# First attention of a three-block model: one head batch's exponentials move ahead of four weight splits and of the first copies, one division ahead of four splits

## Chip, cores and metric

The kernel runs on one core of a Trainium2 chip. The metric is the device time of one execution in microseconds, the median of the runs shown. Engines: PE is TensorE, ACT is ScalarE, DVE is VectorE, POOL is GpSimd, SP is SyncE. Line numbers (L752) are those of the kernel before; the changed kernel has the same ones up to the edit and one more behind it.

## The reference

Three residual blocks over 256 tokens of width 1024, batch 1, float32. The first has a sliding-window attention, the second a gated spatial unit, each followed by a convolutional gated feed-forward layer; the third runs a state-space mixer beside a second attention, and an MLP. The change touches the first attention alone:

```python
qkv = h @ w_qkv + b_qkv                                # 16 query heads, 4 key/value heads of 64
scores = einsum("bnqgrd,bnkgd->bngrqk", q, kb) * 64 ** -0.5 - slopes * dist   # 2 blocks of 128
m = maximum(max(scores), sink)
p = exp(scores - m)
probs = p / (sum(p) + exp(sink - m))
out = einsum("bngrqk,bnkgd->bnqgrd", probs, vb)
return out.reshape(B, S, Q_DIM) @ w_o + b_o
```

The first block of 128 tokens sees only itself, the second sees both, so a head has 128 and 256 score columns, 384 in all.

## The kernel before

**Weights.** All weights come as 336 units of 128 x 1024 floats, one after the other through a ring of six slots: SP loads a unit (L1751), ACT rounds it into a high half (`hi_of`, L143), DVE writes the remainder as a low half (`lo_of`, L148), PE multiplies high by high, high by low and low by high. `hi_to(act, n)` and `lo_to(dve, n)` put the splits of all units up to n at that point of the engine's program. A unit's slot is loaded again once its low half is written. N_QKV1 is 0 and N_WO1 is 12: units 0 to 11 are the first attention's projections to Q, K and V, 12 to 19 its output projection, and 20 is the first of the feed-forward layer.

**Order.** Nothing is scheduled at run time: each engine has a program written out by hand and takes it in order, waiting on semaphores. So what stands behind a waiting instruction on its engine waits with it.

**The first attention** treats 16 heads in four batches of four (g = 0 to 3; head h is 4 g + r):

- PE, `scores` (L694): the score products of a batch.
- DVE, `maxima(g)`: adds the distance term and writes the scores to the SBUF buffer `A_S[g % 3]` (L788, four), reduces the maxima (L792, two) and forms three small statistics (L799, L801, L802). Three buffers serve four batches, so `maxima(3)` overwrites batch 0 and waits until its heads 0 to 3 are transposed (`turned`).
- ACT, `exponentials(g)`: waits for the fifth statistic, one small exponential (L742), then two per head (L747). With a list of heads it does those alone; the wait and L742 come with head 0.
- DVE, `divide(g)`: adds the sums (L807), inverts (L812) and scales the first block (L769); POOL scales the second block (L769).
- PE, `turn(h)`: three transposes of a head (L707) into one of two PSUM banks; ACT, `copy(h)`: copies them to SBUF (L752); a bank is free again when its copy is done. PE, `values(h)`: twelve products with V for a pair of heads (L723).
- ACT, `high(g)`, and DVE, `low(g)`: the high half (L758) and the low half (L818) of a batch's output; PE, `wo1(k)` (L207): twelve products per unit of the output projection, the first ones once batch 0's low half is there.

PE transposes heads 0 and 1 first, and then for each pair of heads h, h + 1: from h = 6 on a projection unit, the transposes of heads h + 2 and h + 3, the values of h and h + 1. Behind the projection lie the residual update (L399 hands over the accumulators) and the feed-forward layer.

Of the kernel before, what the change touches and what calls it, by code (L numbers as in the profile page):

```python
# [20 lines left out]
HEADS, KV_HEADS, DH = 16, 4, 64  # L21
# [58 lines left out]
def build(nc, w, x_in, cols_in, misc_in, tables_in, rows_in, ws_in, wdt_in, out):  # L80
# [57 lines left out]
    def hi_of(act, n, i=0):  # L138
        s = n % RING
        act.wait_ge(raw_loaded[s], 16 * (n // RING + 1) + 16 * i)  # L140
        if n >= RING:
            act.wait_ge(unit_used, n - RING + 1 + RING * i)
        act.activation(w_hi[:, s, :], raw[:, s, :], ACT.Copy).then_inc(hi_done, 1)  # L143

    def lo_of(dve, n, i=0):
        s = n % RING
        dve.wait_ge(hi_done, n + 1 + RING * i)
        dve.tensor_tensor(w_lo[:, s, :], raw[:, s, :], w_hi[:, s, :].bitcast(F32),  # L148
                          ALU.subtract).then_inc(lo_done, 1)
# [3 lines left out]
    def hi_to(act, n):  # L153
        while act_at[0] <= min(n, UNITS - 1):
            hi_of(act, act_at[0])
            act_at[0] += 1

    def lo_to(dve, n):
        while dve_at[0] <= min(n, UNITS - 1):
            lo_of(dve, dve_at[0])  # L160
            dve_at[0] += 1
# [487 lines left out]
    def qk1_dve(dve, j):  # L649

        dve.wait_ge(unit_used, N_QKV1 + j + 1)
        is_k, g = j % (1 + REP) == 0, j // (1 + REP)
        dst = A_K[:, g, :] if is_k else A_Q[:, j - 1 - g, :]
        dve.tensor_scalar(dst, ps[:, qk_bank(j), 0:SEQ], cols[:, C_BQK + j:C_BQK + j + 1],
                          1.0 if is_k else DH ** -0.5, ALU.add, ALU.mult).then_inc(at1.qk, 1)

    def v1_dve(dve):
        dve.wait_ge(unit_used, N_QKV1 + QKT + 2)
        for tt in range(TT):
            dve.tensor_tensor(A_V[:, tt, :], ps[:, 6 + tt, 0:256], misc[:, M_BV:M_BV + 256],  # L660
                              ALU.add).then_inc(at1.v, 1)
# [72 lines left out]
    def attn_act(act, q, first):  # L734
        seen, at, width = attn_plan(first)

        def exponentials(g, heads=range(REP)):
            if heads[0] == 0:
                act.wait_ge(q.stat, 5 * g + 5)
                if g >= 2:  # L740
                    act.wait_ge(q.den, 2 * g - 3)
                act.activation(stq[:, g % 2, 3, :], stq[:, g % 2, 2, :], ACT.Exp).then_inc(q.exp, 1)  # L742
            for r in heads:
                for b in range(TT):
                    s = A_S[:, g % 3, r, at[b]:at[b] + P * len(seen[b])]
                    k = b * REP + r
                    act.activation(s, s, ACT.Exp, bias=stq[:, g % 2, 1, k:k + 1],  # L747
                                   accum_out=stq[:, g % 2, 4, k:k + 1]).then_inc(q.exp, 1)

        def copy(h):  # L750
            act.wait_ge(q.turned, h + 1)
            act.activation(A_PT[:, h % 4, 0:width], ps[:, 4 + h % 2, 0:width],  # L752
                           ACT.Copy).then_inc(q.copied, 1)

        def high(g):
            act.wait_ge(q.out, REP * (g + 1))
            t = KT + 2 * g
            act.activation(a_hi[:, t:t + 2, :].rearrange("p a b -> p (a b)"), ps[:, 6 + g % 2, :],  # L758
                           ACT.Copy).then_inc(q.hi, 1)

        return AttnAct(exponentials, copy, high)
# [103 lines left out]
    def attn1_act(act):  # L865
        at = attn_act(act, at1, True)
        hi_to(act, N_QKV1 + 10)
        at.exponentials(0)
        hi_to(act, N_QKV1 + 13)
        at.exponentials(1)  # L870
        hi_to(act, N_WO1 + RING - 1)
        for g in range(KV_HEADS):
            for r in range(REP):
                at.copy(REP * g + r)
                if r and g + 2 < KV_HEADS:
                    at.exponentials(g + 2, ([0], [1], [2, 3])[r - 1])
            at.high(g)

    def attn1_dve(dve):
        at = attn_dve(dve, at1, True, M_SINK1)  # L880
        for j in range(5):
            lo_to(dve, N_QKV1 + j + 5)
            qk1_dve(dve, j)
        lo_to(dve, N_QKV1 + 10)
        dve.wait_ge(early_loaded, 32)
        at.maxima(0)
        qk1_dve(dve, 5)
        qk1_dve(dve, 6)
        at.maxima(1)
        qk1_dve(dve, 7)  # L890
        lo_to(dve, N_QKV1 + 12)
        at.divide(0)
        qk1_dve(dve, 8)
        qk1_dve(dve, 9)
        lo_to(dve, N_QKV1 + 13)
        at.maxima(2)
        v1_dve(dve)
        at.divide(1)
        lo_to(dve, N_WO1)
        at.maxima(3)  # L900
        at.divide(2)
        at.low(0)
        lo_to(dve, N_WO1 + RING - 1)
        at.low(1)
        at.divide(3)
        at.low(2)
        at.low(3)

# [831 lines left out]
    with nc.Block() as block:  # L1740
# [58 lines left out]
        def _(act):  # L1799
# [8 lines left out]
            act.dma_start(misc[:, 0:M_BS], misc_in[:, 0:M_BS].to_broadcast([P, M_BS])).then_inc(early_loaded, 16)  # L1808
            hi_to(act, 5)
            attn1_act(act)  # L1810
            act.wait_ge(late_loaded, 64)
            act.activation(wdt_hi[:], wdt[:], ACT.Copy).then_inc(d_sem.w_hi, 1)
# [18 lines left out]
        @block.vector  # L1831
        def _(dve):
            norm_dve(dve, first, 8)
            scale_dve(dve, first, 8, x)
            lo_to(dve, 1)
            dve.wait_ge(cols_loaded, 16)
            halves_dve(dve, first, 0)
            attn1_dve(dve)
            dve.wait_ge(d_sem.w_hi, 1)
            dve.tensor_tensor(wdt_lo[:], wdt[:], wdt_hi[:].bitcast(F32), ALU.subtract).then_inc(d_sem.w_lo, 1)  # L1840
            lo_to(dve, N_FFN0 + 1)
            update_dve(dve, updates[0], 1, 1, 0)
            dve.wait_ge(pad_ready, 2)
            ffn_dve(dve, ffn[0], N_FFN0, 0)
            update_dve(dve, updates[1], 2, 2)
            sgu_dve(dve)
            update_dve(dve, updates[2], 3, 3)
            ffn_dve(dve, ffn[1], N_FFN1, 1)
            scaled_update_dve(dve, updates[3], 4, 4)
            mixer_in_dve(dve, at2)  # L1850
            lo_to(dve, N_Z + 5)
            ssd_dve(dve)
            attn2_dve(dve)
            lo_to(dve, N_MLP + 1)
            update_dve(dve, updates[4], 5, 5)
            mlp_dve(dve)
            last_update_dve(dve, updates[5], 6)
# [143 lines left out]
```

## Time and profile before

| | us |
|---|---|
| median of 3 runs | 1163.38 (1161.98 to 1163.70) |
| profiled execution, its own time | 1163.95 |
| its span, first to last instruction | 1162.2 |
| PE busy / DVE busy / ACT busy / POOL busy in the span | 1095.3 / 812.7 / 615.8 / 125.0 |
| mean granted TensorE clock | 0.982 of full |

The page lists engines, slices of the span and the chain of work that ended last, followed back from the end. The timelines list instructions of one engine with their start, length and the idle time ahead of them, and what ended it; a row with "x4" merges four neighbours, and its length runs from the first start to the last end. The windows give each engine's busy time in a stretch, and the clock that the throttle granted to PE, as a share of 2.4 GHz.

### The profile page before, as it was taken

What the parts mean: (1) busy time and instruction counts of PE and PEld (TensorE: products, weight loads), DVE (VectorE), ACT (ScalarE), POOL (GpSimd) and SP (SyncE); (2) the same over time, 40 slices, a digit from 0 to 9 for tenths busy, and PEclk for the clock granted to TensorE, in tenths of its full rate; (3) what the DMA queues carried; (4) which work ended last, traced back from release to release, by engine and by line L of the source; (5) the groups of instructions that cost most, each with busy time, mean ns of one, the idle gap of its engine ahead of it and who ended that gap; (6) DMA issues with size and microseconds to landing.
All of it is one profiled execution on the core that took longest, in us unless ns stands there. A gap on an engine that the chain in (4) does not pass through costs nothing.

```text
span 1162.2 us, 20626 instructions
## 1 busy us (share of the span) xinstructions
PE 1095.3 (94%) x7260; PEld 991.2 (85%) x7260; DVE 812.7 (70%) x1272; ACT 615.8 (53%) x1059; POOL 125.0 (11%) x139
## 2 busy tenths in 40 slices
PE   7997999999999999989999998999788898999997
PEld 7877999999789997779999997999676687999996
DVE  6757877776744567868777777688978657666664
ACT  6665444444756747655444446455338746444442
POOL 0230111111010012201111110000512200000000
PEclk9999999999999999999999999899899999999999
DMA  9254565655555654425655652445001263665540
GB/s 334 90 186 159 186 198 185 196 188 171 189 179 161 204 175 162 156 97 181 199 187 192 192 189 90 164 149 178 18 1 37 91 223 106 203 191 182 191 152 37
DMA packets 51381, 185.08 MB, mean 159 GB/s; under 512 B 5728, under 2 KB 6240, under 8 KB 51328
## 3 DMA queue, kind: packets, MB, share of 16 engines
q1 hardware_dynamic: 49248, 178.28, 47.2%
q0 software_dynamic: 1504, 5.44, 1.4%
q8 instruction: 35, 0.57, 0.2%
q10 hardware_dynamic: 576, 0.64, 0.2%
q14 instruction: 18, 0.15, 0.0%
HBM read 183.28 MB, written 1.05 MB: 159 GB/s over the span
## 4 chain that ended last, share of the span: by engine, by line
PE 83%; DVE 9%; ACT 5%; issue 2%; DMA 0%; DVEq 0%; SPq 0%; ACTq 0%
PE ps L207 25%; PE ps L165 17%; PE ps L166 17%; PE ps L167 17%; DVE w_lo L148 2%; DVE arena L1516 2%; DVE x L422 1%; PE ps L694 1%; DVE arena L415 1%; PE ps L723 1%; ACT arena L747 1%; DVE a_lo L387 1%; PE ps L707 1%; ACT arena L364 1%; PE ps L1398 1%
## 5 line engine op out<-in xcount | busy, mean ns | idle before, releaser
L148 DVE TENSOR_TENSOR w_lo<-raw,w_hi 128x1024 fp32r<-128x1024 f32 x336 | 420.6, 1260 | 148.2 <-ACT w_hi L143 147.9
L143 ACT ACTIVATE w_hi<-raw 128x1024 fp32r<-128x1024 f32 x336 | 348.2, 1056 | 171.1 <-PE ps L167 106.2
L165 PE MATMUL ps<-a_hi,w_hi 128*128 128x256 f32 x1408 | 402.4, 286 | 5.2 <-DVE a_lo L387 4.7
L166 PE MATMUL ps<-a_lo,w_hi 128*128 128x256 f32 x1408 | 400.4, 284 | 0.0
L167 PE MATMUL ps<-a_hi,w_lo 128*128 128x256 f32 x1408 | 400.3, 284 | 0.0
L165 PEld LDWEIGHTS ps<-a_hi,w_hi 128*128 128x128 f32 x1408 | 271.9, 193 | 9.3 <-issue 5.8
L166 PEld LDWEIGHTS ps<-a_lo,w_hi 128*128 128x128 f32 x1408 | 272.1, 193 | 2.5
L167 PEld LDWEIGHTS ps<-a_hi,w_lo 128*128 128x128 f32 x1408 | 271.9, 193 | 0.0
L207 PE MATMUL ps<-w_hi,a_hi 128*128 128x512 f32 x496 | 157.8, 399 | 7.3 <-DVE a_lo L1142 3.0
L207 PE MATMUL ps<-w_lo,a_hi 128*128 128x512 f32 x496 | 153.6, 391 | 0.0
L207 PE MATMUL ps<-w_hi,a_lo 128*128 128x512 f32 x496 | 153.4, 390 | 0.0
L207 PEld LDWEIGHTS ps<-w_lo,a_hi 128*128 128x128 f32 x496 | 93.2, 188 | 20.5
L207 PEld LDWEIGHTS ps<-w_hi,a_lo 128*128 128x128 f32 x496 | 93.2, 188 | 20.1
L207 PEld LDWEIGHTS ps<-w_hi,a_hi 128*128 128x128 f32 x496 | 86.0, 189 | 23.6 <-DVE w_lo L148 4.6
L572 POOL TENSOR_TENSOR arena<-arena 128x256 f32<-128x256 f32 x44 | 47.1, 1071 | 314.1 <-ACT arena L559 314.1
L559 ACT ACTIVATE arena<-arena 128x256 f32<-128x256 f32 x44 | 18.4, 418 | 99.2 <-DVE arena L599 99.2
L165 PE MATMUL ps<-w_hi,a_hi 128*128 128x512 f32 (+1 forms) x160 | 60.5, 378 | 1.4 <-DVE a_lo L387 0.9
L564 ACT ACTIVATE a_hi<-arena 128x256 fp32r<-128x256 f32 x44 | 18.4, 417 | 77.8 <-DVE arena L605 76.1
L166 PE MATMUL ps<-w_lo,a_hi 128*128 128x512 f32 (+1 forms) x160 | 59.0, 369 | 0.0
L167 PE MATMUL ps<-w_hi,a_lo 128*128 128x512 f32 (+1 forms) x160 | 59.0, 369 | 0.0
L599 DVE SCALAR_TENSOR_TENSOR arena<-pad,cols,arena 128x256 f32<-128x256 f32 x88 | 42.7, 485 | 10.2 <-DVE arena L595 0.3
L165 PEld LDWEIGHTS ps<-w_hi,a_hi 128*128 128x128 f32 x160 | 30.2, 189 | 8.6 <-issue 2.9
(186 smaller groups left out, 1081.8 us busy)
## 6 DMA issues: line engine op xcount, KB each, us to landing
raw<-in_w SPq DMA_DIRECT2D x336, 512.0 KB, 4.2
row<-in_rows POOLq DMA_DIRECT2D x7, 512.0 KB, 3.9
x<-in_x SPq DMA_DIRECT2D x2, 512.0 KB, 4.6
out<-x SPq DMA_DIRECT2D x4, 256.0 KB, 2.0
misc<-in_misc POOLq DMA_DIRECT2D x1, 512.0 KB, 6.9
arena<-in_ws POOLq DMA_DIRECT2D x1, 512.0 KB, 9.8
tab<-in_tables POOLq DMA_DIRECT2D x1, 320.0 KB, 3.3
tab<-in_tables POOLq DMA_DIRECT2D x1, 256.0 KB, 3.5
```

The source lines that it names most:

```text
L143: act.activation(w_hi[:, s, :], raw[:, s, :], ACT.Copy).then_inc(hi_done, 1)
L148: dve.tensor_tensor(w_lo[:, s, :], raw[:, s, :], w_hi[:, s, :].bitcast(F32), ALU.subtract).then_inc(lo_done, 1)
L165: pe.matmul(o, l_hi, r_hi, start=first, stop=False)
L166: pe.matmul(o, l_hi, r_lo, start=False, stop=False)
L167: return pe.matmul(o, l_lo, r_hi, start=False, stop=last)
L207: mm = pe.matmul(ps[:, 2 * tt + c, :], a[:, slot, t], b[:, s, c * 512:(c + 1) * 512], start=f, stop=z)
L364: act.activation(junk[:, :], ybuf[:, tt, :] if bias else acc[tt], ACT.Square, accum_out=st[:, tt:tt + 1]).then_inc(u.sum, 1)
L559: act.activation(F_GL[:, b, :], F_CV[:, b, :], ACT.Gelu_apprx_tanh).then_inc(f.gelu, 1)
L564: act.activation(a_hi[:, f_slot(t), :], F_PR[:, b, :], ACT.Copy).then_inc(f.hi, 1)
L572: pool.tensor_tensor(F_GR[:, b, :], F_GL[:, b, :], ROW, ALU.mult).then_inc(f.scaled, 1)
L599: dve.scalar_tensor_tensor(F_CV[:, b, :], pad[:, b, k:k + SEQ], col(k), F_CV[:, b, :], ALU.mult, ALU.add).then_inc(f.conv, 1)
L1516: ins = dve.scalar_tensor_tensor(e, e, dts[:, V_DT, t:t + 1], S_CB[:, k % 2, d, :], ALU.mult, ALU.mult)
```

## The change

On ACT, `exponentials(2)` is moved as a whole: before, it stood in pieces between the copies of batch 0 (behind copies 1, 2 and 3); now it stands directly behind `exponentials(1)` and ahead of the splits of units 14 to 17. Into its old place between the copies of batch 0 come the pieces of `exponentials(3)`, which before stood between the copies of batch 1. On DVE, `divide(3)` goes from behind `low(1)` to ahead of the splits of units 14 to 17. No instruction is added or taken away.

```diff
@@ attn1_act
         at.exponentials(0)
         hi_to(act, N_QKV1 + 13)
         at.exponentials(1)
+        at.exponentials(2)
         hi_to(act, N_WO1 + RING - 1)
         for g in range(KV_HEADS):
             for r in range(REP):
                 at.copy(REP * g + r)
-                if r and g + 2 < KV_HEADS:
-                    at.exponentials(g + 2, ([0], [1], [2, 3])[r - 1])
+                if g == 0 and r:
+                    at.exponentials(3, ([0], [1], [2, 3])[r - 1])
             at.high(g)
@@ attn1_dve
         at.maxima(3)
         at.divide(2)
         at.low(0)
+        at.divide(3)
         lo_to(dve, N_WO1 + RING - 1)
         at.low(1)
-        at.divide(3)
         at.low(2)
         at.low(3)
```

On ACT, from the end of batch 1's exponentials to the copy of head 2, before the change: the splits (L143) and two copies (L752) come first, then the small exponential of batch 2 (L742) and its head 0 (L747, two).

```order
L747 ACTIVATE arena,stq<-arena,stq 128x256
L143 ACTIVATE w_hi<-raw 128x1024 x4
L752 ACTIVATE arena<-ps 128x384 x2
L742 ACTIVATE stq<-stq 128x8
L747 ACTIVATE arena,stq<-arena,stq 128x128
L747 ACTIVATE arena,stq<-arena,stq 128x256
L752 ACTIVATE arena<-ps 128x384
```

The same stretch with the change; its first L742 is batch 2's, its second batch 3's.

```order
L742 ACTIVATE stq<-stq 128x8
L747 ACTIVATE arena,stq<-arena,stq 128x128
...
L143 ACTIVATE w_hi<-raw 128x1024 x4
L752 ACTIVATE arena<-ps 128x384 x2
L742 ACTIVATE stq<-stq 128x8
L747 ACTIVATE arena,stq<-arena,stq 128x128
L747 ACTIVATE arena,stq<-arena,stq 128x256
L752 ACTIVATE arena<-ps 128x384
```

So batch 2's nine exponentials (L742 and eight L747) stand ahead of the four splits, and what stands between copies 1 and 2 is batch 3's head 0.

On DVE, around the splits of units 14 to 17 (L148 x4), as one piece of the difference:

```order
 L769 TENSOR_TENSOR arena<-arena,stq 128x4x128
 L818 TENSOR_TENSOR a_lo<-ps,a_hi 128x512
+L807 TENSOR_TENSOR stq<-stq 128x8
+L812 RECIPROCAL stq<-stq 128x8
+L769 TENSOR_TENSOR arena<-arena,stq 128x4x128
 L148 TENSOR_TENSOR w_lo<-raw,w_hi 128x1024 x4
-L818 TENSOR_TENSOR a_lo<-ps,a_hi 128x512
-L807 TENSOR_TENSOR stq<-stq 128x8
-L812 RECIPROCAL stq<-stq 128x8
-L769 TENSOR_TENSOR arena<-arena,stq 128x4x128
-L818 TENSOR_TENSOR a_lo<-ps,a_hi 128x512 x2
```

The division of batch 3 (L807, L812, L769) now comes ahead of those splits; the low half of batch 1 (L818) stays behind them.

## Rows read from the trace of the kernel before

**Rows 1.** The page's first line.

```profile
span 1162.2 us, 20626 instructions
```

**Rows 2.** The page's part 4, shares of the chain by engine.

```profile
PE 83%; DVE 9%; ACT 5%; issue 2%; DMA 0%; DVEq 0%; SPq 0%; ACTq 0%
```

**Rows 3.** Chain of waits around the first attention: start us, us, what.

```profile
58.27 1.54 ACT arena L747 x7
...
62.72 2.95 PE ps L207 x12
```

**Rows 4.** PE's timeline there: start us, us, engine, line, out<-in, count [idle before <-releaser].

```profile
55.45 0.90 PE L707 MATMUL ps<-tab,arena 128*128 128x128 f32 x6 [0.34 <-ACT arena L752]
...
58.42 0.52 PE L707 MATMUL ps<-tab,arena 128*128 128x128 f32 x3 [0.72 <-ACT arena L752]
...
61.02 0.90 PE L707 MATMUL ps<-tab,arena 128*128 128x128 f32 x6 [1.27 <-ACT arena L752]
...
74.36 0.82 PE L707 MATMUL ps<-tab,arena 128*128 128x128 f32 x6
```

**Rows 5.** ACT's timeline there.

```profile
40.64 0.19 ACT L742 ACTIVATE stq<-stq 128x8 f32<-128x8 f32 x1
...
44.25 2.23 ACT L143 ACTIVATE w_hi<-raw 128x1024 fp32r<-128x1024 f32 x2
...
54.81 0.87 ACT L752 ACTIVATE arena<-ps 128x384 f32<-128x384 f32 x2 [0.87 <-PE ps L707]
55.57 0.21 ACT L742 ACTIVATE stq<-stq 128x8 f32<-128x8 f32 x1
...
59.91 0.58 ACT L758 ACTIVATE a_hi<-ps 128x512 fp32r<-128x512 f32 x1
...
61.13 0.22 ACT L742 ACTIVATE stq<-stq 128x8 f32<-128x8 f32 x1
...
81.95 3.90 ACT L143 ACTIVATE w_hi<-raw 128x1024 fp32r<-128x1024 f32 x4
```

**Rows 6.** DVE's timeline there.

```profile
51.01 0.16 DVE L802 TENSOR_TENSOR stq<-misc,stq 128x8 f32<-128x8 f32 x1
...
56.39 1.95 DVE L788 SCALAR_TENSOR_TENSOR arena<-tab,ps 128x384 f32<-128x384 f32 x4 [1.76 <-PE ps L707]
...
60.50 0.16 DVE L802 TENSOR_TENSOR stq<-misc,stq 128x8 f32<-128x8 f32 x1
...
61.62 0.68 DVE L818 TENSOR_TENSOR a_lo<-ps,a_hi 128x512 fp32r<-128x512 f32 x1
62.22 5.72 DVE L148 TENSOR_TENSOR w_lo<-raw,w_hi 128x1024 fp32r<-128x1024 f32 x4
```

**Rows 7.** POOL's timeline there.

```profile
68.93 2.40 POOL L769 TENSOR_TENSOR arena<-arena,stq 128x1024 f32<-128x1024 f32 x1 [5.48 <-DVE stq L812]
```

**Rows 8.** Windows: us, busy PE, PEld, DVE, ACT, POOL (instructions), granted clock, DMA share, GB/s.

```profile
60.00:61.00 1.00, 0.00 (x0) 0.01 (x1) 0.87 (x6) 1.00 (x4) 0.20 (x1) 1.00 0.84 299
92.30:96.60 4.30, 0.00 (x0) 0.00 (x0) 4.01 (x6) 2.49 (x6) 0.59 (x1) 1.00 0.03 11
96.80:100.40 3.60, 3.60 (x19) 3.60 (x20) 1.58 (x3) 0.10 (x1) 0.53 (x1) 0.53 0.51 150
```

**Rows 9.** PE's timeline in the second attention.

```profile
892.92 1.09 PE L723 MATMUL ps<-arena 128*64 128x128 f32 x16
895.62 0.63 PE L707 MATMUL ps<-tab,arena 128*128 128x128 f32 x4 [1.61 <-ACT arena L752]
...
899.33 1.98 PE L723 MATMUL ps<-arena 128*64 128x128 f32 x16
901.24 1.12 PE L707 MATMUL ps<-tab,arena 128*128 128x128 f32 x4
```

**Rows 10.** Windows in the second attention, columns as above.

```profile
899.00:899.50 0.50, 0.50 (x5) 0.17 (x5) 0.47 (x2) 0.50 (x3) 0.00 (x0) 0.50 0.00 0
902.50:903.00 0.50, 0.00 (x0) 0.00 (x0) 0.25 (x1) 0.50 (x3) 0.00 (x0) 1.00 0.00 0
```

## Prediction, made before the change was run

> **What bounds the kernel now.** I read the page first, then the chain of waits around the first attention, then the timelines of TensorE (PE), ScalarE (ACT), VectorE (DVE) and GpSimd (POOL) there, and last the granted clock. The profiled span is 1162.2 us [rows 1], and 83% of the chain that ended last is PE's work [rows 2]: this kernel loses time wherever PE has nothing to do. So the question is what PE waits for between the last score products and the first output projection, and whether the change makes that wait shorter or longer.
>
> In the chain of waits this place is the exception: from 54.81 to 61.0 us ACT stands on it, with copies and, between them, the third batch's exponentials (1.54 us in one piece for most of the last two heads) [rows 3]. PE shows it from its side: it idles 0.34, 0.72 and 1.27 us, together 2.33 us, ahead of three groups of transposes (L707), each time until an ACT copy (L752) [rows 4]. From 62.7 us on, the chain is PE alone: twelve products of the first projection unit in 2.95 us [rows 3], and so on until the accumulators are handed over. Whatever moves the first projection moves everything behind it by as much, since nothing on that chain waits for a clock on the wall or for a DMA.
>
> **The change, part by part.** Batch 0 to 3 are the four groups of four heads.
>
> *1. The first copies wait for batch 2's exponentials and the four weight splits behind them.* ACT's exponentials of a batch may start when DVE has written its statistics. For batch 2 the last of them (L802) starts at 51.01 and takes 0.16 us, so it ends at 51.17 [rows 6]. Until then ACT, which finished batch 1 at 44.25 [rows 5], has nothing ahead of it that it may do: the four splits (L143), of which it did two at 44.25 and the others before the first copy, now stand behind the exponentials, and ACT takes its instructions in order. A batch of exponentials takes 44.25 - 40.64 = 3.61 us [rows 5], so from about 51.2 to 54.8. Then come four splits, 3.90 us for four by the row at 81.95 [rows 5], with nothing to wait for (all four were done before the first copy even so): to 58.7. The first copy, before at 54.81, starts 3.9 us later. Had the splits stayed ahead, it would not have moved at all.
>
> *2. The copies of heads 2 and 3 now wait for batch 3's maxima.* ACT's next work behind copies 0 and 1 is the exponentials of batch 3. Their statistics come from DVE's maxima of batch 3, which overwrite batch 0's scores and so must wait until heads 0 to 3 are transposed: before, L788 waited 1.76 us for PE's L707 [rows 6]. Heads 2 and 3 are transposed behind copies 0 and 1. From the first copy to the start of the maxima it took 56.39 - 54.81 = 1.58 us; the maxima themselves run from 56.39 to the end of L802 at 60.66, 4.27 us [rows 5, 6]. So the maxima start at 60.3 and end at 64.6, and ACT, done with copy 1 at 59.5 (two copies take 0.87), stands still for 5.1 us. Before, it went from the copies to an exponential at 55.57, 0.76 us after the first copy started [rows 5]; now it does so 5.9 us after. This adds 5.1 us, and copies 2 and 3, transposes of heads 4 and 5 and the values of heads 2 and 3 are all queued behind it. No deadlock comes of it: the maxima need only heads 0 to 3 transposed, and those wait for copies 0 and 1.
>
> *3. From there to the projection nothing changes.* Exponentials of heads 0 to 3 with two copies between them, then the batch's high half (L758): 55.57 to 59.91, 4.34 us [rows 5], of the same shapes for batch 3 as for batch 2. From L758 to the first product of the projection: 62.72 - 59.91 = 2.8 us [rows 3, 5]. So the sum at full clock is 3.9 + 5.1 = **9.0 us**, and the first projection starts at about 71.7.
>
> *4. What ACT no longer does later* is the old place of batch 3's exponentials, from 61.13 on [rows 5]. But for the first 1.5 us they lay beside the first projection unit (62.7 to 65.7 [rows 3]), and PE waited for no copy behind them, to 74.36 and beyond [rows 4]: gain 0.
>
> *5. DVE's division of batch 3, ahead of the splits and not behind them.* Before, batch 3 was scaled by POOL from 68.93 for 2.40 us, to 71.33 [rows 7], and the transposes that read it (heads 12 and 13) ran at 74.36 [rows 4]: 3.0 us to spare, so being sooner is worth 0. It now stands at about 70.2, and heads 12 and 13 at 74.36 + 9 = 83.4. The four DVE splits that it is moved ahead of, 5.72 us [rows 6], then run from about 71.2 to 77; the first of them is wanted by the third projection unit, which begins at 74.36 - 2.95 = 71.4 now [rows 3, 4] and at 80.4 with the shift. Also 0. SP's queue loads the next weights as those splits finish, 9 us later than before, as their users are; no DMA is issued by ACT or POOL past which anything moves. If that cover failed, the price would be a part of one split, about 1.2 us.
>
> *6. The clock.* PE now idles from 55.1 (where it did before, 55.45 - 0.34 [rows 4]) to 59.4, 0.64 behind the first copy's start. It transposes heads 2 and 3 and forms the first values, to 61.1, and idles again to 66.1, when the exponentials of one head and copy 2 have followed the maxima. No row of this stretch shows so long an idle time. The nearest: PE does nothing from 92.3 to 96.6, and from 96.8 to 100.4 the granted clock reads 0.50 (1.2 of 2.4 GHz) [rows 8]. In the second attention, where PE also waits for copies (1.61 us ahead of 895.62 [rows 9]), it reads 0.50 at 899 and 1.00 at 902.5, after value products and transposes alone [rows 9, 10]. So a drop is likely at each of the two, of some 3.5 us as in those rows. Its price there: four transposes 1.12 us for 0.63, 0.12 each; sixteen value products 1.98 us for 1.09, 0.056 each [rows 9]. On the path lie the transposes of heads 2 and 3 (six, 0.73), of head 5 (three, 0.37) and the values of heads 2 and 3 (twelve, 0.67): 1.77 us, less the 0.1 by which those values end ahead of ACT's exponentials: 1.6 to 1.7. Bounds: 0 if the clock stays up; if it stays down until the first projection unit is through, six transposes, twelve values (0.73 + 0.67) and 2.95 us for that unit come on top, 6.2 in all. I take **1.6**, since rows 9 and 10 have just this work, and there the clock came back.
>
> *The sum:* the profiled execution took 1163.95 us (its span and 1.75 around it); 9.0 + 1.6 = 10.6 makes 1174.6. It lies 0.57 above the median of the three runs, 1163.38; on that footing 1174.0.
>
> **The rivals.**
> (a) *The clock stays up.* For it: the drop follows some idle times here and not others (at 60 to 61, with PE idle for 1.27 us, it reads 1.00 [rows 4, 8]). Against it: the idle time is as long as the one at 92 to 96 [rows 8], twice. 1163.38 + 9.0 = 1172.4.
> (b) *The clock stays down into the projection.* The two idle times follow each other with 1.6 us of work between. Against it: the return at 902.5 [rows 10]. 1163.38 + 9.0 + 6.2 = 1178.6. The Trainium skill, "TensorE: Matmul & The Clock Gate", section "Part 4: PE-mode transpose", says that transposes do not count as busy TensorE time in the way that other matmuls do, which would keep the clock down for longer. By that rule this rival would be the forecast; rows 9 and 10 speak against it, though the values there are ordinary matmuls.
> (c) *Only the splits count:* ACT finds batch 3's maxima ready, and step 2 falls away. That needs the maxima done by 59.5, and by step 2 they do not start before 60.3; it stays in for what step 2 may have missed. 1163.38 + 3.9 = 1167.3.
> (d) *The other side: not slower.* Batch 2's exponentials fill idle ACT time between 51.2 and 54.8 and leave the chain, on which they stood [rows 3], and the copies follow each other. It decides at one point: the first copy must start no later than 54.81. Even so, the first batch's low half (L818) stands on DVE behind the maxima until 61.62 + 0.68 = 62.30 [rows 6], and the projection needs it, so of the 2.33 us of idle time at most 0.3 comes back: 1163.1. Against it: the order on ACT itself, with four splits between.
> That the change does not do what it says is no rival: the order of instructions shows it.
>
> **How the numbers follow.** Forecast 46%, (a) 24%, (b) 20%, (c) 6%, (d) 4%. 0.2% is 2.3 us, about what a measurement of this kernel can tell from no change. Forecast, (a), (b) and (c) are all slower by more: 0.96; (d) is 0.03 within 0.2% and 0.01 faster. The range runs from (a) to (b), 1172.4 to 1178.6, widened by 2.4 below and 1.4 above, about one such stretch either way, because half-clock stretches further on may fall differently once everything is shifted (3.5 us at half clock cost at most half of that, 1.75): 1170 to 1180. Left out are (c), (d) and the tails.
>
> **What would show it.** In ACT's timeline: L742 of batch 2 at 51.2 after an idle time of some 6.9 us that ends on DVE's L802; four L143 from 54.8; the first L752 at 58.7; a second idle time of 5.1 us that ends on DVE's L802. In PE's: idle times of about 4.2 and 4.9 us before L707, and the first L207 at 71.7 (full clock) to 74. In the windows: a granted clock near 0.50 somewhere between 59 and 70. From the first L207 on, the same spacing as before. The prediction is wrong if the first copy comes at 55, if ACT does not idle between the second and third copy, or if the shift of 9 to 11 us at the first L207 has shrunk when the accumulators are handed over (L399).

## The result and the profile after

| | before | after |
|---|---|---|
| median, six runs each, us | 1163.54 (1161.98 to 1165.92) | 1177.32 (1175.07 to 1180.49) |
| profiled execution, its own time | 1163.95 | 1178.74 |
| its span | 1162.2 | 1177.0 |
| mean granted clock in it | 0.982 | 0.971 |

The ratio is 1.0114, with a 95% interval of 1.0096 to 1.0132: by it, slower by 13.3 us (11.2 to 15.4), where 10.6 had been forecast. The page of after, span and busy time of each engine:

```profile
span 1177.0 us, 20626 instructions
...
PE 1103.4 (94%) x7260; PEld 997.8 (85%) x7260; DVE 815.5 (69%) x1272; ACT 617.2 (52%) x1059; POOL 125.9 (11%) x139
```

Same instructions, and ACT's work is the same to 1.4 us; PE is busy for 8.1 us more, because some of its products ran at half clock. ACT's timeline of after (start us, us, engine, line, out<-in, count, [idle before <-releaser]), against [rows 5]:

```profile
50.96 0.21 ACT L742 ACTIVATE stq<-stq 128x8 f32<-128x8 f32 x1 [6.86 <-DVE stq L802]
...
54.59 3.88 ACT L143 ACTIVATE w_hi<-raw 128x1024 fp32r<-128x1024 f32 x4
58.37 0.84 ACT L752 ACTIVATE arena<-ps 128x384 f32<-128x384 f32 x2
64.84 0.21 ACT L742 ACTIVATE stq<-stq 128x8 f32<-128x8 f32 x1 [5.63 <-DVE stq L802]
...
70.09 0.60 ACT L758 ACTIVATE a_hi<-ps 128x512 fp32r<-128x512 f32 x1 [0.79 <-PE ps L723]
```

Both predicted waits stand here. The first L742 (batch 2's) comes after 6.86 us of idle time; exponentials and four splits follow, and the first copy starts at 58.37. Behind copies 0 and 1 ACT idles 5.63 us for L802, the statistics of batch 3. PE's timeline of the same stretch, against [rows 4]:

```profile
54.00 0.88 PE L707 MATMUL ps<-tab,arena 128*128 128x128 f32 x6
58.98 1.51 PE L707 MATMUL ps<-tab,arena 128*128 128x128 f32 x6 [4.11 <-ACT arena L752]
60.43 1.55 PE L723 MATMUL ps<-arena 128*64 128x128 f32 x12
66.44 0.88 PE L707 MATMUL ps<-tab,arena 128*128 128x128 f32 x3 [4.47 <-ACT arena L752]
67.69 0.88 PE L707 MATMUL ps<-tab,arena 128*128 128x128 f32 x3 [0.37 <-POOL arena L769]
68.49 1.55 PE L723 MATMUL ps<-arena 128*64 128x128 f32 x12
71.21 1.52 PE L707 MATMUL ps<-tab,arena 128*128 128x128 f32 x6 [1.17 <-ACT arena L752]
72.66 1.55 PE L723 MATMUL ps<-arena 128*64 128x128 f32 x12
74.14 1.22 PE L207 MATMUL ps<-w_hi,a_hi 128*128 128x512 f32 x2
```

Two idle times of 4.11 and 4.47 us, near the forecast of 4.2 and 4.9. But from 58.98 on each group takes about 1.7 times as long as its shape does at full clock (six transposes 1.51 us for 0.88 in the first row, three 0.88 for 0.52 in [rows 4]), and so do the first projection products (L207). (The row at 67.69 names POOL; copy 3 ended at 67.54, and POOL's scaling of that batch had ended at 56.1: the name is wrong, the wait is ACT's.) The windows of after say the same of the clock (columns as in [rows 8]: us, busy PE, PEld, DVE, ACT, POOL, granted clock, DMA share, GB/s):

```profile
55.00:60.00 5.00, 1.02 (x5) 1.05 (x6) 0.00 (x0) 4.21 (x6) 4.97 (x8) 0.69 0.45 151
60.00:65.00 5.00, 1.97 (x15) 1.24 (x13) 4.33 (x11) 0.16 (x2) 0.00 (x0) 0.50 0.81 247
65.00:70.00 5.00, 3.19 (x18) 2.16 (x18) 0.81 (x2) 4.30 (x19) 2.39 (x1) 0.50 0.41 166
70.00:75.00 5.00, 3.83 (x22) 3.06 (x21) 4.21 (x5) 2.34 (x5) 3.20 (x2) 0.50 0.00 0
75.00:80.00 5.00, 5.00 (x29) 3.88 (x28) 5.00 (x4) 0.00 (x0) 2.52 (x1) 0.76 0.38 123
```

The clock is at 1.2 GHz from 57 us, while PE still idles, to about 77.4, when the projection has run for 3.3 us. The chain of waits of after, from there to the feed-forward layer (start us, us, what), against [rows 3]:

```profile
74.20 4.48 PE ps L207 x12
...
102.56 1.24 DVE arena L399
...
109.61 3.78 PE ps L237 x16
113.40 0.87 PE ps L343 x4
...
118.09 0.36 PE ps L165
```

The first projection unit takes 4.48 us for 2.95. L399, the hand-over, stood at 89.57 before, so the shift there is 12.99; L343's four at 0.87 were 0.48 before, and the first product of the feed-forward layer (L165) was at 104.58: shift 13.51. From 118 to 122 the clock reads 0.57, a stretch that ran at 1.00 before. At the end the shift is the 14.8 of the spans.

**Where the 14.8 us come from.** Measured from the first transposes (54.00 here, 54.23 before), the first L207 is 11.7 later: the first copy 3.8; from it to batch 3's L742 5.7 (6.47 for 0.76); from there to L758 0.9 (5.25 for 4.34); from L758 to L207 1.3 (4.05 for 2.74). At full clock the 5.7 is 5.1 (a run below shows 5.84 for the 6.47). So the two waits are 3.8 + 5.1 = 8.9 us, and half clock takes 0.6 + 0.9 + 1.3 = 2.8 up to the projection and 1.5 in its first unit; together 13.2, which is the shift of the hand-over measured in the same way. The end is 15.0 later by that measure, so 1.8 more came behind the hand-over, by the stretches just named.

### The profile page after: what moved, and what is told of

Read it like the earlier page. It is cut to its first block, busy times and chain, and to the rows that moved or that the text cites. A ratio compares the mean times of both kernels' runs of the same rounds, so it can differ in the third digit from the quotient of the medians.

```text
span 1177.0 us, 20626 instructions
## 1 busy us (share of the span) xinstructions
PE 1103.4 (94%) x7260; PEld 997.8 (85%) x7260; DVE 815.5 (69%) x1272; ACT 617.2 (52%) x1059; POOL 125.9 (11%) x139
## 4 chain that ended last, share of the span: by engine, by line
PE 82%; DVE 10%; ACT 5%; issue 2%; DMA 0%; DVEq 0%; POOL 0%; SPq 0%; ACTq 0%
PE ps L207 25%; PE ps L165 17%; PE ps L167 17%; PE ps L166 17%; DVE w_lo L148 2%; DVE arena L1517 2%; DVE x L422 1%; PE ps L723 1%; DVE arena L415 1%; PE ps L707 1%; PE ps L694 1%; DVE a_lo L387 1%; ACT arena L747 1%; ACT arena L364 1%; PE ps L1399 1%
## 5 line engine op out<-in xcount | busy, mean ns | idle before, releaser
L148 DVE TENSOR_TENSOR w_lo<-raw,w_hi 128x1024 fp32r<-128x1024 f32 x336 | 422.8, 1267 | 148.7 <-ACT w_hi L143 148.6
L143 ACT ACTIVATE w_hi<-raw 128x1024 fp32r<-128x1024 f32 x336 | 348.5, 1056 | 173.2 <-PE ps L167 108.6
L165 PE MATMUL ps<-a_hi,w_hi 128*128 128x256 f32 x1408 | 402.6, 286 | 4.3 <-DVE a_lo L387 4.3
L165 PEld LDWEIGHTS ps<-a_hi,w_hi 128*128 128x128 f32 x1408 | 272.5, 194 | 8.4 <-issue 5.6
L207 PE MATMUL ps<-w_hi,a_hi 128*128 128x512 f32 x496 | 158.5, 401 | 7.3 <-DVE a_lo L1143 3.0
L207 PE MATMUL ps<-w_lo,a_hi 128*128 128x512 f32 x496 | 153.9, 391 | 0.0
L207 PE MATMUL ps<-w_hi,a_lo 128*128 128x512 f32 x496 | 153.7, 391 | 0.0
L207 PEld LDWEIGHTS ps<-w_lo,a_hi 128*128 128x128 f32 x496 | 93.5, 188 | 20.7
L207 PEld LDWEIGHTS ps<-w_hi,a_lo 128*128 128x128 f32 x496 | 93.4, 188 | 20.2
L207 PEld LDWEIGHTS ps<-w_hi,a_hi 128*128 128x128 f32 x496 | 86.4, 190 | 23.9 <-DVE w_lo L148 4.6
L165 PE MATMUL ps<-w_hi,a_hi 128*128 128x512 f32 (+1 forms) x160 | 60.4, 378 | 1.4 <-DVE a_lo L387 1.0
L165 PEld LDWEIGHTS ps<-w_hi,a_hi 128*128 128x128 f32 x160 | 30.1, 188 | 8.6 <-issue 2.9
```

What stands on the lines that cost most here:

```text
L165: pe.matmul(o, l_hi, r_hi, start=first, stop=False)
L207: mm = pe.matmul(ps[:, 2 * tt + c, :], a[:, slot, t], b[:, s, c * 512:(c + 1) * 512], start=f, stop=z)
```

## The experiments

The theory behind them: ACT's order makes two waits, about 9 us, and what lies over that is the clock that falls in them; the move on DVE costs nothing. Rivals: the DVE part takes a share; the splits alone are to blame; or the time beyond 9 us has nothing to do with the clock. All kernels, with the start of the first L207 and of L399 in the profiled execution, the shift of L399 against before, and the time at half clock, summed from windows of 1 us over the whole span. The first transposes start between 54.0 and 55.0 in these executions, for reasons ahead of them (54.99 in batch 2 alone, 54.76 in the ACT part alone), so the shift is measured from them:

| kernel | median, us | ratio, 95% interval | L207 | L399 | L399's shift | half clock |
|---|---|---|---|---|---|---|
| before | 1163.4 to 1164.2 | | 62.65 | 89.57 | | 41.4 |
| after | 1177.32 | 1.0114 (1.0096 to 1.0132) | 74.14 | 102.56 | 13.2 | 68.8 |
| ACT part alone | 1177.53 | 1.0110 (1.0071 to 1.0149) | 74.89 | 102.22 | 12.1 | 61.9 |
| DVE part alone | 1171.04 | 1.0061 (1.0040 to 1.0082) | 62.53 | 95.39 | 5.9 | 48.0 |
| splits first | 1173.79 | 1.0076 (1.0049 to 1.0103) | 70.89 | 99.01 | 9.5 | 64.4 |
| batch 3 back, with DVE part | 1174.88 | 1.0102 (1.0070 to 1.0134) | 66.77 | 99.28 | 9.7 | 48.3 |
| batch 2 alone, no DVE part | 1168.13 | 1.0038 (1.0025 to 1.0051) | 68.62 | 95.50 | 5.2 | 41.2 |
| spare products, 28 and 30 | 1175.53 | 1.0104 (1.0086 to 1.0122) | 73.92 | 100.80 | 11.3 | 41.6 |
| spare products, 17 and 18 | 1176.71 | 1.0093 (1.0072 to 1.0114) | 73.33 | 101.26 | 11.3 | 55.3 |
| spare products in all four waits | 1173.29 | 1.0084 (1.0068 to 1.0100) | 71.47 | 98.36 | 8.9 | 41.5 |
| DVE part, POOL's product later | 1167.21 | 1.0024 (1.0011 to 1.0036) | 62.68 | 93.24 | 3.7 | 48.4 |
| reordered | 1166.65 | 1.0023 (1.0013 to 1.0032) | 63.30 | 91.73 | 2.0 | 44.8 |
| reordered, low half early | 1162.07 | 0.9985 (0.9973 to 0.9998) | 60.31 | 87.23 | -2.3 | 41.4 |

**The two parts apart.** ACT's part alone (the division of batch 3 back in its place):

```diff
         at.low(0)
-        at.divide(3)
         lo_to(dve, N_WO1 + RING - 1)
         at.low(1)
+        at.divide(3)
```

> The changed kernel with DVE's division of batch 3 put back behind batch 1's low half; ACT's order as changed. Theory (all of the loss comes from ACT's order: 3.8 us until the first copy, 5.1 us until the maxima of batch 3, the rest clock): the same time as the changed kernel, 1177 us give or take 2, first L207 near 74. Rival (moving the division is part of the loss, since the four splits behind it ran 8.5 us in place of 5.7): 2 to 3 us faster than the changed kernel, 1174 to 1175.

Measured 1177.53 us (1173.11 to 1179.97), within 0.2 of after: ACT's order alone brings a loss of the same size, as far as an interval of 4.5 us to either side can tell. In the trace, too, the first L207 comes 20.13 us behind the first transposes, and 20.14 in after. The other part alone, in the kernel before (the same lines the other way round):

> The kernel before with the division of batch 3 alone moved ahead of the four splits. Theory: not free by itself. The division must wait for batch 3's exponentials, done at 65.6 here, so the splits start near 66.7 in place of 62.2, run 5.7 to 8.5 us beside POOL, and batch 1's low half comes at 72.4 to 75.2 plus 0.7; the third projection unit, before at 71.5, waits for it: 1.6 to 4.4 us slower than before, 1165 to 1168. Rival (what the prediction said of the move: worth 0): 1163.5.

Measured 1171.04 (1169.08 to 1173.45): by itself the "sooner" division is not free, and costs more than the expected 1165 to 1168. DVE's timeline of this kernel, then PE's:

```profile
65.52 0.17 DVE L807 TENSOR_TENSOR stq<-stq 128x8 f32<-128x8 f32 x1 [3.34 <-ACT arena L747]
...
66.57 8.51 DVE L148 TENSOR_TENSOR w_lo<-raw,w_hi 128x1024 fp32r<-128x1024 f32 x4
```

```profile
75.74 1.12 PE L207 MATMUL ps<-w_hi,a_hi 128*128 128x512 f32 x2 [4.29 <-DVE a_lo L818]
```

With batch 3's exponentials in their old, late place the division stands 3.34 us idle and holds four splits up, which start at 66.57 instead of 62.22 [rows 6] and take 8.51 us instead of 5.72. PE's third projection unit waits for batch 1's low half (L818), which stands behind them, until 75.74, instead of about 71.4 [rows 3, 4], and then runs mostly at half clock (4.60 us for 2.95). So the two parts belong together: the early division cost time in both runs that kept batch 3's exponentials late (this one and batch 3 back, below), and no time that shows beside ACT's early ones.

**Which of ACT's two waits.** Splits first: three of the four splits ahead of batch 2's exponentials (the third already waits for its ring slot until 49.97).

```diff
         at.exponentials(1)
+        hi_to(act, N_WO1 + RING - 2)
         at.exponentials(2)
-        hi_to(act, N_WO1 + RING - 1)
...
             at.high(g)
+            hi_to(act, N_WO1 + RING - 1)
```

> The changed kernel with three of the four splits ahead of batch 2's exponentials and the fourth behind batch 0's high half, so that only the wait for batch 3's maxima is left. Theory: first copy at 54.6 to 54.8 as before the change, maxima end at 60.6, first L207 at 67.8 at full clock: 5.1 us plus 1.5 to 5 us of half clock, 1170 to 1173.6. Rival 1 (the splits' delay is hidden behind the wait for the maxima): 1177. Rival 2 (the wait for the maxima costs nothing by itself): 1163.5.

Measured 1173.79 (1169.91 to 1174.31). ACT's timeline of this kernel, and then PE's:

```profile
54.79 0.86 ACT L752 ACTIVATE arena<-ps 128x384 f32<-128x384 f32 x2
60.65 0.21 ACT L742 ACTIVATE stq<-stq 128x8 f32<-128x8 f32 x1 [5.00 <-DVE stq L802]
...
66.39 1.05 ACT L143 ACTIVATE w_hi<-raw 128x1024 fp32r<-128x1024 f32 x1
```

```profile
62.25 0.87 PE L707 MATMUL ps<-tab,arena 128*128 128x128 f32 x3 [5.14 <-ACT arena L752]
...
70.89 1.22 PE L207 MATMUL ps<-w_hi,a_hi 128*128 128x512 f32 x2
```

The first copy is back at 54.8, where it was before [rows 5]: its 3.8 us are the splits' alone. The wait for the maxima stands by itself, 5.00 us on ACT and 5.14 on PE, with the clock low from 59.9 to 73.6. The first L207 is 3 us later than 67.8, which full clock would have given; half clock is behind part of that, the fourth split at 66.39, ahead of copies 4 and 5, behind another.

Batch 3's exponentials back among the copies of batch 1, batch 2's still early:

```diff
-                if g == 0 and r:
+                if g == 1 and r:
                     at.exponentials(3, ([0], [1], [2, 3])[r - 1])
```

> The changed kernel with batch 3's exponentials put back between the copies of batch 1, so that only the delay of the first copy is left. Theory: first copy at 58.4, no idle ACT time that ends on L802 behind copy 1; the first L207 then waits for batch 0's low half, which stands on DVE behind the maxima and the division of batch 2: at 66.5 or so, 4 us later than before, plus 0 to 4 us of half clock: 1167.5 to 1171.5. Rival (the maxima are late in any order and hold the rest up as much): 1175 or more.

Measured 1174.88 (1173.97 to 1178.39): a miss. PE's timeline and DVE's show why:

```profile
59.20 1.51 PE L707 MATMUL ps<-tab,arena 128*128 128x128 f32 x6 [4.12 <-ACT arena L752]
60.64 1.55 PE L723 MATMUL ps<-arena 128*64 128x128 f32 x12
62.12 0.97 PE L707 MATMUL ps<-tab,arena 128*128 128x128 f32 x6
...
66.77 0.70 PE L207 MATMUL ps<-w_hi,a_hi 128*128 128x512 f32 x2
...
79.87 1.22 PE L207 MATMUL ps<-w_hi,a_hi 128*128 128x512 f32 x2 [4.21 <-DVE a_lo L818]
```

```profile
69.67 0.17 DVE L807 TENSOR_TENSOR stq<-stq 128x8 f32<-128x8 f32 x1 [3.00 <-ACT arena L747]
...
70.72 8.50 DVE L148 TENSOR_TENSOR w_lo<-raw,w_hi 128x1024 fp32r<-128x1024 f32 x4
```

The first projection came at 66.77, 4 us late as expected: the second wait is gone. But the division had been left in its early place, and the third projection unit waited 4.21 us for L818, as with the DVE part alone (4.29). With it put back as well (the diffs of this run and of the first together):

> Only batch 2's exponentials moved ahead of the splits; batch 3's between the copies of batch 1 and the division of batch 3 behind batch 1's low half, as before the change. Theory (the run with batch 3's exponentials put back lost its time at the third projection unit, where the division that waits for them holds up the splits and batch 1's low half): first L207 at 66.8 again, but no wait ahead of the third unit; 4 us later than before plus 0 to 2 us of half clock: 1167.5 to 1169.5. Rival (the delay of the first copy is itself worth 10 us): 1174.

Measured 1168.13 (1166.70 to 1168.99), 4.3 above before's 1163.84 and as expected: the first wait by itself, with some half clock behind it, is about 4 us. From 1168.13 to 1177.53, the ACT part alone, the place of batch 3's exponentials is worth 9.4 (9.1 with each against before in its own session): the 5.1 of the wait, and a time at half clock of 61.9 us and not 41.2.

**The clock.** Spare products, whose result nobody reads, keep PE at work in its waits:

```diff
+        def warm(products):
+            for _ in range(products):
+                pe.matmul(ps[:, 7, 0:P], ident, ident, start=True, stop=True)
...
         at.turn(1)
+        warm(28)
         for h in range(0, HEADS, 2):
+            if h == 2:
+                warm(30)
```

> The changed kernel with 28 spare products of 128 columns (into a PSUM bank that nobody reads then) behind the transposes of heads 0 and 1, and 30 behind the first values, so that PE works through most of its two long idle times; no other order is changed. Theory (9.0 us of the loss are the two waits, about 5 to 6 the half clock that they bring on): granted clock 1.00 through 55 to 78, first L207 near 71.5, 1172 to 1173.5. Rival (the waits alone cost it all, the half clock lies beside other work): 1177, as the changed kernel.

Measured 1175.53 (1174.89 to 1176.58): a miss of size. Each such product is two rows, so 28 of them took 6.42 us and 30 took 6.96, longer than the waits they were to fill. The clock was 1.00, but the first L207 was at 73.92. With 17 and 18 in the same places:

> As the run with spare products, with 17 and 18 of them in place of 28 and 30: each was two instructions of 0.11 us there, so they ran 6.3 and 7.0 us and held PE up themselves; now 3.8 and 4.0 us, inside the idle times of 4.1 and 4.5. Theory (9 us are the two waits, 5 to 6 us the half clock): granted clock 1.00 through 55 to 78, first L207 at 71.5 to 71.9, 1172 to 1173.5. Rival (the half clock costs nothing beside the waits): 1177.

Measured 1176.71 (1172.07 to 1177.42): the time that the rival named, but no test of it, since the clock did not stay up. Smaller idle times were left, of 0.92, 0.73 and 1.16 us, and the clock read 0.50 from 68.7 to 75.5; L207 came at 73.33. With 17, 20, 3 and 5, one group in each of the four waits ahead of a transpose (the new ones: `warm(3)` between `turn(4)` and `turn(5)`, `warm(5)` ahead of the transposes of heads 6 and 7):

> The changed kernel with spare products in all four gaps up to the projection: 17 behind the transposes of heads 0 and 1, 20 behind the first values, 3 between the transposes of heads 4 and 5, 5 behind the values of heads 2 and 3 (the run with 17 and 18 still fell to half clock at 68.7, behind gaps of 0.9, 0.7 and 1.2 us, and stayed there into the projection). Theory (9 us are the two waits, the rest is half clock): granted clock 1.00 from 55 to the hand-over of the accumulators, first L207 at 71.5 to 72.2, hand-over at 98.3 to 99.2 (before: 89.57), and 1172 to 1174.5, the upper end if the update behind it runs more half clock than before. Rival (the waits alone cost the 13 us at the hand-over): first L207 past 73.5, 1176 or more.

Measured 1173.29 (1172.59 to 1174.40). Windows of this kernel, then ACT's timeline, PE's and the chain of waits:

```profile
55.00:60.00 5.00, 4.68 (x43) 4.29 (x41) 0.00 (x0) 4.38 (x6) 5.00 (x8) 1.00 0.41 127
...
70.00:75.00 5.00, 5.00 (x36) 3.95 (x35) 4.93 (x6) 0.94 (x3) 4.57 (x2) 1.00 0.00 0
```

```profile
58.54 0.84 ACT L752 ACTIVATE arena<-ps 128x384 f32<-128x384 f32 x2
64.38 0.21 ACT L742 ACTIVATE stq<-stq 128x8 f32<-128x8 f32 x1 [5.00 <-DVE stq L802]
```

```profile
71.47 0.73 PE L207 MATMUL ps<-w_hi,a_hi 128*128 128x512 f32 x2
```

```profile
98.36 1.24 DVE arena L399
```

This is after's order on ACT and DVE at full clock. L207 and L399 are each 8.9 later than before, measured from the first transposes, the wait for the maxima is 5.00 us, and half clock is 41.5 us in the whole span, as in before (41.4). So the two waits are 9 to 10 us (8.9 by the trace, 9.9 by the medians of one session, 1173.29 and 1163.41), and the clock is the rest: 4.0 between the medians, and 1177.0 - 1170.7 = 6.3 us between the two profiled spans, 4.4 of it up to the hand-over. The intervals of the two ratios just overlap, but the shortest run of after (1175.07) is longer than the longest of this kernel (1174.40). The Trainium skill, "TensorE: Matmul & The Clock Gate", section "HAM oscillation — how this bites in real kernels", says of a kernel whose TensorE waits for transfers that the waits let its clock fall, so that the work behind each of them starts cold, and that work should be arranged so that it stays warm; after and this run agree, with 20.5 us at half clock in the stretch and none.

**What the early exponentials can be made to give.** All of batch 0 and part of batch 1 copied ahead of batch 3's exponentials, and DVE's order changed to match:

```diff
@@ attn1_act
         at.exponentials(1)
+        hi_to(act, N_WO1 + RING - 2)
         at.exponentials(2)
+        for h in range(6):
+            at.copy(h)
+        at.high(0)
+        at.copy(6)
+        at.copy(7)
         hi_to(act, N_WO1 + RING - 1)
-        for g in range(KV_HEADS):
+        at.exponentials(3)
+        at.high(1)
+        for g in range(2, KV_HEADS):
...
-                if g == 0 and r:
-                    at.exponentials(3, ([0], [1], [2, 3])[r - 1])
@@ attn1_dve
-        lo_to(dve, N_WO1)
-        at.maxima(3)
         at.divide(2)
+        at.maxima(3)
         at.low(0)
+        lo_to(dve, N_WO1 + 3)
+        at.low(1)
         at.divide(3)
         lo_to(dve, N_WO1 + RING - 1)
-        at.low(1)
```

> A version meant to do what the change does without its waits: three splits, batch 2's exponentials, copies 0 to 5, batch 0's high half, copies 6 and 7, the fourth split, batch 3's exponentials in one piece, batch 1's high half; on DVE the division of batch 2 ahead of batch 3's maxima, batch 0's low half right behind them, two splits, batch 1's low half, the division of batch 3, two splits. Theory: no idle PE time at heads 4 and 5; the first L207 waits for DVE's maxima and low half only: at 61.5 in place of 62.65, 1.1 us faster than before, 1162.5, the same within 0.2%. Rival (a new wait at the third projection unit or at heads 12 and 13): 1164 or more.

Measured 1166.65 (1165.67 to 1167.82): a miss. DVE's timeline, POOL's and PE's:

```profile
55.10 1.44 DVE L807 TENSOR_TENSOR stq<-stq 128x8 f32<-128x8 f32 x1 [0.33 <-ACT arena L747]
...
61.25 1.08 DVE L799 TENSOR_TENSOR stq<-stq,misc 128x8 f32<-128x8 f32 x1
...
62.52 0.68 DVE L818 TENSOR_TENSOR a_lo<-ps,a_hi 128x512 fp32r<-128x512 f32 x1
```

```profile
54.13 2.40 POOL L769 TENSOR_TENSOR arena<-arena,stq 128x1024 f32<-128x1024 f32 x1 [8.36 <-DVE stq L812]
...
60.36 1.93 POOL L769 TENSOR_TENSOR arena<-arena,stq 128x1024 f32<-128x1024 f32 x1
```

```profile
63.30 0.70 PE L207 MATMUL ps<-w_hi,a_hi 128*128 128x512 f32 x2 [2.76 <-issue]
```

Two tiny statistics (0.16 us elsewhere; [rows 6] has one of the same shape) take 1.44 and 1.08 us; each ends within 0.05 us of POOL's scaling (56.53 and 62.29). The low half of batch 0 stands behind them and behind the maxima, to 63.20, and PE waits for it until 63.30 (the profile names no releaser for these 2.76 us). The first unit then falls to half clock from 64.6 to 68.0, and the hand-over is 2.0 later than before. With that low half between the maxima's L788 and their reductions:

```diff
-        def maxima(g):
+        def maxima(g, between=lambda: None):
...
+            between()
             dve.wait_ge(q.biased, REP * (g + 1))
...
-        at.maxima(3)
-        at.low(0)
+        at.maxima(3, lambda: at.low(0))
```

> The version with reordered copies, and batch 0's low half between the score additions and the reductions of batch 3's maxima. Theory: first L207 at 60.6, 2.0 us sooner than before: 1161.5. Rival (the reductions, now later, make the exponentials and the division of batch 3 late for heads 12 and 13, which PE would reach at 72.3): no faster than 1163.5.

Measured 1162.07 (1158.47 to 1164.59), 12 runs against 25 of before at 1163.84; ratio 0.9985, 0.9973 to 0.9998. PE's timeline of this kernel:

```profile
55.45 0.90 PE L707 MATMUL ps<-tab,arena 128*128 128x128 f32 x6 [0.34 <-ACT arena L752]
...
60.31 0.74 PE L207 MATMUL ps<-w_hi,a_hi 128*128 128x512 f32 x2
```

Of the 2.33 us that PE idled before [rows 4], 0.34 is left, and the first L207 is 2.34 sooner. It beats both kernels, before by 0.15%, and by no more than 0.3% at the end of its interval.

**DVE and POOL.** The DVE part alone again, with POOL's masking product (L1779, `G_WS`) moved behind its next wait, so that it no longer runs beside the four splits:

```diff
+            pool.wait_ge(updates[0].biased, TT)
             pool.wait_ge(late_loaded, 64)
             pool.wait_ge(ws_loaded, 16)
             pool.tensor_tensor(G_WS, G_WS, ...)
-            pool.wait_ge(updates[0].biased, TT)
```

> The kernel before with the division of batch 3 alone moved ahead of the four splits, and POOL's product with the mask (L1779) put behind the residual update, so that it no longer runs beside those splits. Theory (a split on DVE stands still while POOL works on a product of its own): four splits in 6.1 us in place of 8.5, the third projection unit at about 73.4 in place of 75.7, 1168.5 to 1169.5. Rival (the splits are slow for another reason): 8.5 us and 1171 as without the move.

Measured 1167.21 (1164.05 to 1170.37), 3.8 less than with the product in its place, and less than the 1168.5 to 1169.5 that were expected. DVE's timeline:

```profile
66.71 6.32 DVE L148 TENSOR_TENSOR w_lo<-raw,w_hi 128x1024 fp32r<-128x1024 f32 x4
```

The same four splits, 6.32 us for 8.51, with one of POOL's two products still beside them.

## Why the prediction held, and where it was off

The direction and the mechanism were right: 1174.0 was forecast, with 1170 to 1180, and 1177.32 came. The two waits were forecast at 9.0 us and took 8.9; the clock behind them was put too low, and the time is inside the range because rival (b), with more half clock, was its upper end. By its steps:

1. *The first copies wait for batch 2's exponentials and four splits*: forecast L742 at 51.2, splits at 54.8, first copy at 58.7, 3.9 late; in the trace 50.96, 54.59 and 58.37, 3.8 late once the 0.23 by which this trace runs ahead is allowed for. Shown by its removal (splits first) and by itself (batch 2 alone).
2. *Copies 2 and 3 wait for batch 3's maxima*: forecast 5.1; 5.63 in after, 5.00 where the clock stayed up. Shown in the same two ways.
3. *Nothing else changes at full clock*: with the spare products in all waits, 8.9 at the first L207 and 8.9 at the hand-over, with the sum at 9.0.
4. *The old place of batch 3's exponentials gives nothing*: no gain appears in the chain behind the first L207.
5. *The division sooner is worth 0*: right in the sum, as far as the two medians can tell (with and without it, 1177.32 and 1177.53), but the splits were not 5.72 us long and did not run from 71.2 to 77. DVE's timeline of after, and POOL's:

```profile
72.37 8.50 DVE L148 TENSOR_TENSOR w_lo<-raw,w_hi 128x1024 fp32r<-128x1024 f32 x4
```

```profile
71.80 2.40 POOL L769 TENSOR_TENSOR arena<-arena,stq 128x1024 f32<-128x1024 f32 x1 [4.21 <-DVE stq L812]
74.16 3.35 POOL L1780 TENSOR_TENSOR arena<-arena,tab 128x1024 f32<-128x1024 f32 x1
```

   They ended at 80.87. The cover named there held: the third projection unit came at 84.6 only. That the move is not free without ACT's part, the prediction did not see.
6. *The clock*: **this term failed in size.** I took 1.6, with the words "since rows 9 and 10 have just this work, and there the clock came back". Here it did not come back with transposes and values: it stayed at half until the projection had run for 3.3 us, and then stretches behind the hand-over ran at half clock that had not. By the medians of after and of the kernel with spare products the term is 4.0; by their traces it is 4.4 up to the hand-over and 6.3 to the end. Whether the last 2 us are the change's stays open: the same stretches ran at half clock with the low half early too, where no such wait stands ahead of them. That the profiled execution came so near to rival (b), 1178.74 for 1178.6, is luck in part: (b)'s sum was made without the stretches behind the hand-over and with more in the first unit (2.95 for the measured 1.5), and its own terms add up to 6.0 or 6.1, not 6.2. ([Rows 8] also read 0.53, not 0.50, from 96.8 to 100.4, since that window takes in both edges of the stretch; nothing hangs on it.) The nearest row had the same work, but in a different rhythm: there, PE had no second long wait 1.6 us behind the first. That this is the reason is not shown; with one wait alone the same work stood at half clock for 3.4 us in one run and for 6.8 in another (the last section).

Rival (a), 1172.4, is what the kernel with spare products in all waits does, 1173.29; rival (c) falls with the second wait; rival (d) did not occur, though its reasoning held where the last reordering took it up: the splits had to go ahead and the low half had to be freed from behind the maxima, and the first L207 then came 2.34 us sooner, the size of the 2.33 us of idle time.

## What to carry to other kernels

Moving work up on an engine that takes its program in order costs the sum of what then stands behind each wait; count it by the last releaser of the moved work, as here (L802 of batch 2, L802 of batch 3), and look at everything queued behind it. A wait that is new on the bounding engine's path has a second price, the clock: here 9 us of waits cost about 4 us more by half clock (6 in the profiled execution), and the "same work" row gave 1.6. Before moving a division or split on VectorE, look at what GpSimd runs beside it at the new time.

## What the runs showed that was not expected

- **Some of VectorE's work stands still beside GpSimd's.** Four splits take 4.62 us with no POOL product beside them (ACT part alone, the row below), 6.32 with one, 8.50 with two; a 128x8 addition takes 1.44 us instead of 0.16 and ends as POOL's product ends. L818, one of whose operands lies in PSUM, keeps its 0.68 even beside POOL's product (at 61.49 in the DVE part alone, where POOL scales from 60.94 to 63.33). No idle time shows it: only the duration of the row. The Trainium skill, "SBUF — State Buffer", section "SBUF: two separate sides", says that the two engines share a pair of ports, and that a VectorE operation with two SBUF inputs and a GpSimd operation that reads SBUF shut each other out, the first to start holding the pair for its whole instruction; these rows agree. POOL's masking product can be the one that waits (L1780: 3.35 us beside the splits in after, 2.39 with VectorE idle in the ACT part alone), but it need not (2.42 beside the splits in the DVE part alone).

```profile
72.08 4.62 DVE L148 TENSOR_TENSOR w_lo<-raw,w_hi 128x1024 fp32r<-128x1024 f32 x4
```

- **When the clock falls and comes back** stays open; the order of PE's work does not settle it. The clock fell at 57 in after, 2 us into PE's first wait, and at 58.95 with batch 3 back, 3.9 us into the same wait. There PE worked on without a pause from 59.20, and transposes fell from 1.51 us for six to 0.97 at 62.12, with nothing but transposes and values behind it: 3.4 us at half clock. Batch 2 alone gives PE the same products and the same wait up to there, and its clock was low for 6.8 us (58.7 to 65.6). In after, with the same first work and then a wait of 4.47, it stayed low for 20.5 us, and in the ACT part alone, with the same order on ACT and PE, for 17.1. No run had transposes alone, so the rule that rival (b) draws on is neither shown nor refuted.
- **The residual update's half clock varies though nothing in it was moved:** 3.4 us in before (97 to 100); 6.8 in after from 108 to 115, and 3.4 from 118 to 122 in the layer behind it; 6.8 (93.3 to 100.1) and 3.4 (103.6 to 107.0) with the low half early, which is faster than before all the same. The six runs of after spread by 5.4 us, and the two shortest (1175.07 and 1175.81) are those with the highest mean clock, 0.976 and 0.975 for 0.971 or 0.972.
